# A planned eight-core decoder step: state chain from VectorE to GpSimd, attention in halves, store queue by time

### What does this kernel compute?

```python
# layer 0: x += concat(A, B) @ w_out_ab
s = q @ k.T * scale + bias              # 128 queries against own and previous block
p = softmax(concat([s, sink]))[..., :-1]; A = p @ v
B = gelu(u) * (W_s @ layernorm(gelu(v)) + b)
# layer 1: HGRN2, per head
f = lb + (1 - lb) * sigmoid(fl); kk = 1 - f
S_t = diag(f_t) S_{t-1} + kk_t i_t^T;   o_t = S_t^T q_t
x += (rms(o) * sigmoid(g)) @ w_out_c
# both layers
x += (silu(rms(x) @ w_gate) * (rms(x) @ w_up)) @ w_down
```

### Which lines change?

Layer 1: each link of the state chain becomes a product and a sum on GpSimd, through the state buffer; k, and the samples' f, become affine functions on ScalarE. Attention: the units of scores and outputs are split by key-value group, with two banks and one bank each. Planning: `SLACK` is reduced, a table `LEAD` shifts the places per kind, some needs get a lag, several durations are changed. SyncE's queue becomes a list of errands with times of their own.

```diff
-SLACK = dict(pe=0.12, act=0.05, dve=0.05, pool=0.05)
+SLACK = dict(pe=0.02, act=0.02, dve=0.05, pool=0.02)
+LEAD = dict(AT1=-0.022, AT2=0.236, AT3=-0.082, ..., SSZ=-0.04, VG=-0.012)
...
-                start, u, where = min((x for x in found if x[0] <= first), key=lambda x: x[1].vt)
+                start, u, where = min((x for x in found if x[0] <= first), key=lambda x: x[1].vt + LEAD.get(x[1].k, 0.0))
...
-                x.ready = max(x.ready, end + LAT[n])
+                x.ready = max(x.ready, end + LAT[n] + x.lags.get(u, 0.0))
...
-            seq.append(Unit("AT1", st, [("pe", 0.9), ("act", 2.4), ("dve", 0.7)], 4, blk=b, mixer=m))
+            seq += [Unit("AT1", st, [("pe", 0.44), ("act", 1.25), ("dve", 1.0)], 2, blk=b, q=g, mixer=m) for g in range(2)]
...
-        h1 = [Unit("HS1", st, [("pe", 0.07 * nf), ("dve", 0.2 + 0.14 * nf + 0.35 * nf), ("act", 0.4 * nf)], ...
+        h1 = [Unit("HS1", st, [("pe", 0.07 * nf), ("dve", 0.2 + 0.14 * nf), ("pool", 0.2 + 0.95 * nf), ("act", 0.4 * nf)], ...
...
-    turns["sp"] = sorted(units + [t for t in dict.fromkeys(t for u in units for t in u.w) if t.keeper], key=lambda x: x.landing if x.k == "TILE" else x.end)
+def errands(kinds):
+    for t in dict.fromkeys(t for k in kinds for u in kinds[k] for t in u.w):
+        if t.keeper:
+            out.append(Errand("KEEP", t.landing, t))
...
+    for u in kinds["D"] + kinds["DS"]:
+        if u.layer == 1 and u.ends:
+            out.append(Errand("Y", u.end, u))
+            if u.blk in (2, 3, 4):
+                out.append(Errand("ROW", max(u.end + 10.0, g.end if u.blk > 2 else 0.0), u, u.blk + 12))
...
+    return sorted(out, key=lambda x: x.t)
...
# ScalarE, unit HF, after its tanh (VectorE's part of HF goes)
+                    e.activation(out=km(u.h)[:, 0:width], in_=th(u.h)[:, 0:width], func=AF.Identity, scale=pp[:, 16 + u.h:17 + u.h], bias=pp[:, 8 + u.h:9 + u.h]).then_inc(km_done, 1)
...
# VectorE, unit HS1
-                    for i in range(nf):
-                        e.scalar_tensor_tensor(out=Sst[:, u.h, :] if i == nf - 1 else rr[...], in0=rr[...] if i else Sst[:, u.h, :], scalar=s[:, 16 + nf + i:17 + nf + i],
-                                               in1=rr[:, i * 128:(i + 1) * 128], op0=ALU.mult, op1=ALU.add)...
# GpSimd, unit HS1
+                    for i in range(nf):
+                        before = rr[:, (i - 1) * 128:i * 128] if i else Sst[:, u.h, :]
+                        e.tensor_tensor(out=Sst[:, u.h, :], in0=before, in1=s[:, 16 + nf + i:17 + nf + i].broadcast_to([128, 128]), op=ALU.mult).then_inc(pool_own, 1)
+                        own += 1
+                        e.wait_ge(pool_own, own)
+                        e.tensor_tensor(out=Sst[:, u.h, :] if i == nf - 1 else rr[:, i * 128:(i + 1) * 128], in0=Sst[:, u.h, :], in1=rr[:, i * 128:(i + 1) * 128], op=ALU.add)...
```

More of the change, by code:

```diff
@@ L186, in __init__ @@
         self.bk, self.no, self.vt = [], 0, 0.0
-        self.needs, self.behind, self.keeps, self.gives, self.end, self.row = [], [], False, [], None, 0.0
+        self.needs, self.lags, self.behind, self.keeps, self.gives, self.end, self.row = [], {}, [], False, [], None, 0.0
         self.starts, self.chunk, self.three, self.vno = [], None, None, 0
@@ L213, in norm_units @@
     else:
-        three = (Unit("N1", st, [("act", 1.15), ("pool", 1.2)], blk=blk, gain=gain), Unit("NH", st, [("act", 1.05)], blk=blk, gain=gain),
+        three = (Unit("N1", st, [("act", 1.3), ("pool", 1.0)], blk=blk, gain=gain), Unit("NH", st, [("act", 1.2)], blk=blk, gain=gain),
                  Unit("N2", st, [("pe", 0.47), ("dve", 1.25)], 1, blk=blk, gain=gain))
@@ L243, in l0_units @@
         if b - 1 in full:
-            seq.append(Unit("AT2", st, [("pe", 0.6), ("dve", 2.2)], 2, blk=b - 1, mixer=m))
+            seq += [Unit("AT2", st, [("pe", 0.28), ("dve", 1.0)], 1, blk=b - 1, q=g, mixer=m) for g in range(2)]
         seq.append(Unit("QK2", st, [("pe", 0.32 if f else 0.07), ("act", 1.1 if f else 0.6)], 1, blk=b, mixer=m))
@@ L255, in l0_units @@
         seq.append(ga.pop(0))
-    seq.append(Unit("AT2", st, [("pe", 0.6), ("dve", 2.2)], 2, blk=full[-1], mixer=m))
+    seq += [Unit("AT2", st, [("pe", 0.28), ("dve", 1.0)], 1, blk=full[-1], q=g, mixer=m) for g in range(2)]
     if st.samples:
@@ L290, in l1_units @@
         nt = len(tiles(0, width))
-        hf = [Unit("HF", st, [("pe", MM(8 * nt, width / nt)), ("act", ex + 0.2), ("dve", 0.4)], nt, [wf], h=2 * p + hh, p=p, norms=[n2[b] for b in st.body] if p == 0 else [], mixer=m) for hh in range(2)]
+        hf = [Unit("HF", st, [("pe", MM(8 * nt, width / nt)), ("act", 2 * ex + 0.1 * nt + (0.5 if st.samples else 0.1))], nt, [wf], h=2 * p + hh, p=p, norms=[n2[b] for b in st.body] if p == 0 else [], mixer=m) for hh in range(2)]
         vg = {c: [Unit("VG", st, [("pe", 8 * 4 * 0.11 if g[0] == SB else MM(8 * len(g), 256)), ("act", 0.6)], 1, [wt], grp=g, p=p, c=c, norms=[n2[b] for b in g] if p == 0 else [], mixer=m)
@@ L432, in link @@
                 n += kinds["O"][0:1]
+                u.lags[kinds["O"][0]] = 6.0 + 2.0 * (u.blk - 5)
             if u.src is None and st is STAGES[2]:
@@ L435, in link @@
             if u.src is None and st is STAGES[3]:
-                n += kinds["GXS"]
+                n += kinds["GXS"] if u.blk == 15 else []
+                x = next(x for x in kinds["D"] if x.layer == 1 and x.ends and x.blk == min(u.blk - 12, 4))
+                n.append(x)
+                u.lags[x] = 22.0
         elif u.k in ("NH", "N2", "SNH", "SN2"):
@@ L474, in link @@
         elif u.k == "GXS":
-            n += kinds["GVS"] + get("GX", st=st) + [x for x in kinds["D"] if x.layer == 1 and x.ends and x.blk in (3, 4)]
+            x = next(x for x in kinds["D"] if x.layer == 1 and x.ends and x.blk == 4)
+            n += kinds["GVS"] + get("GX", st=st) + [x]
+            u.lags[x] = 22.0
         elif u.k == "GWS":
@@ L504, in link @@
         elif u.k == "SSQ":
-            n += get("SSA", h=u.h) + get("HK", st=st, h=u.h)
+            n += get("SSA", h=u.h) + get("HK", st=st, h=u.h) + back(u, "SSQ", 4)
+            for x in back(u, "SSQ", 4):
+                u.lags[x] = 20.0
         elif u.k == "SSY":
@@ new lines, in errands @@
+def errands(kinds):
+    out, one = [], lambda k, **kw: next(u for u in kinds[k] if all({"blk": u.blk, "gain": u.gain, "layer": u.layer, "ends": u.ends, "h": u.h}[x] == y for x, y in kw.items()))
+    for t in dict.fromkeys(t for k in kinds for u in kinds[k] for t in u.w):
+        if t.keeper:
+            out.append(Errand("KEEP", t.landing, t))
+    first = [u for u in kinds["GU"] if u.j == 0 and u.lo == u.st.sl((u.st.body if u.layer == 0 else u.st.out)[0]).start]
+    c0 = first[2].starts[0]
+    o0 = kinds["O"][0]
+    out.append(Errand("ROW", o0.w[1].landing, o0, 5))
+    out.append(Errand("ROW", o0.w[1].landing, o0, 6))
+    for blk in (7, 8, 9):
+        out.append(Errand("ROW", max(o0.w[1].landing, kinds["WS"][0].end, kinds["TB"][1].end) + 0.01, o0, blk))
+    out.append(Errand("ROWS", c0))
+    for blk in (10, 11):
+        out.append(Errand("ROW", c0 + 0.1, None, blk))
+    for blk, u in ((12, one("NH", blk=0, gain=0)), (13, one("NH", blk=1, gain=2))):
+        out.append(Errand("ROW", max(c0 + 0.2, u.end), u, blk))
+    for i, u in enumerate(first[6:8]):
+        out.append(Errand("CACHE", u.end + 3.0, u, i))
+    q = kinds["QNS"][0]
+    out.append(Errand("NEW", q.end, q))
+    out.append(Errand("VROW", max(q.end, kinds["QKT"][0].w[1].landing), kinds["QKT"][0]))
+    g = kinds["GXS"][0]
+    out.append(Errand("GVS", g.end))
+    for u in kinds["D"] + kinds["DS"]:
+        if u.layer == 1 and u.ends:
+            out.append(Errand("Y", u.end, u))
+            if u.blk == 3:
+                out.append(Errand("W0", u.end + 10.0))
+            if u.blk in (4, 6):
+                out.append(Errand("LN", u.end + 10.0, u, u.blk))
+            if u.blk in (2, 3, 4):
+                out.append(Errand("ROW", max(u.end + 10.0, g.end if u.blk > 2 else 0.0), u, u.blk + 12))
+            if u.blk == 4:
+                out.append(Errand("ROW", u.end, None, 17))
+    out.append(Errand("NK", one("QN", blk=LAST).end))
+    out.append(Errand("GL", one("GX", blk=LAST).end))
+    s0 = min(u.starts[0] for u in kinds["HF"] if u.st.samples)
+    for u in kinds["SSQ"]:
+        out.append(Errand("STATE", s0 if u.no < 4 else kinds["SSQ"][u.no - 4].end + 10.0, u, u.no))
+        out.append(Errand("STATED", u.end, u, u.no))
+    for u in kinds["HS1"]:
+        if LAST in u.st.body:
+            out.append(Errand("SP", u.end, u))
+    return sorted(out, key=lambda x: x.t)
@@ L694, in build_program @@
     turns = plan(units)
+    turns["sp"] = errands(kinds)
     es = ExitStack()
@@ L950, in pe @@
                             e.wait_ge(*freed(x.bk[0]))
-                    for i, (g, kb) in enumerate(((0, 0), (0, 1), (1, 0), (1, 1))):
-                        b = u.bk[i]
+                    for kb, b in enumerate(u.bk):
```

(175 more changed lines are left out.)

60 lines of the change are left out of this document (27 added, 33 removed).

### What did one profiled run look like?

How to read it: one execution, slowest core, us unless ns; L and a number is a source line. 1 busy time by engine, 2 the same in 40 slices (tenths; PEclk the granted TensorE clock), 3 DMA queues, 4 the chain that set the end, 5 groups by cost and what they waited for, 6 DMA issues and landing times.

```text
span 1758.8 us, 35802 instructions; the slowest of 8 cores (1747.2 to 1758.8 us)
## 1 busy us (share of the span) xinstructions
PE 1613.2 (92%) x11831; PEld 988.1 (56%) x11831; DVE 955.6 (54%) x1939; ACT 709.5 (40%) x1335; POOL 445.1 (25%) x760
## 2 busy tenths in 40 slices
PE   4689999989998999997999999988788899999998
PEld 2345445656656666564465757554455367676443
DVE  3654544655545775653444555465655547655333
ACT  4755233543345673742034513353333256443100
POOL 3432232112221222420422232222322321212110
PEclk9899999999999999998999999997999899999999
DMA  9848899968979779688596989975567355463742
GB/s 201 167 59 124 138 175 184 163 99 135 209 146 178 133 139 196 111 223 180 167 223 162 172 206 174 225 136 139 142 162 161 127 156 146 110 171 101 250 153 81
DMA packets 77999, 278.17 MB, mean 158 GB/s; under 512 B 8848, under 2 KB 10544, under 8 KB 77792
## 3 DMA queue, kind: packets, MB, share of 16 engines
q0 software_dynamic: 56544, 204.50, 61.7%
q1 hardware_dynamic: 21280, 71.39, 11.7%
HBM read 368.60 MB, written 50.36 MB: 238 GB/s over the span
## 4 chain that ended last, share of the span: by engine, by line
PE 75%; DVE 9%; issue 6%; ACT 3%; POOL 3%; DMA 3%; DVEq 0%; SPq 0%; ACTq 0%; POOLq 0%
PE bank L834 63%; PE bank L1042 5%; DVE tf L1519 2%; PE bank L868 1%; DMA wt<-wall 1%; DVE tf L1557 1%; POOL wt L1661 1%; PE bank L954 1%; DMA wsc<-wt 1%; ACT hb L1149 1%; POOL qst L1647 1%; DVE tf L1504 1%; DVE hT L1345 1%; PE bank L1049 1%; DVE sm L1511 1%
## 5 line engine op out<-in xcount | busy, mean ns | idle before, releaser
L834 PE MATMUL bank<-hT,wt 128*128 128x264 bf16 (+3 forms) x5184 | 843.3, 319 | 6.8 <-DVE ft L1350 4.3
L834 PEld LDWEIGHTS bank<-hT,wt 128*128 128x128 bf16 x5184 | 507.6, 99 | 290.3 <-issue 24.7
L834 PE MATMUL bank<-wt,af 128*128 128x512 bf16 x1452 | 331.2, 381 | 2.6 <-DVE af L1355 2.3
L1661 POOL DMA_DIRECT2D wt<-wall x272 | 150.7, 558 | 675.4 <-PE bank L834 519.2
L1154 ACT ACTIVATE ft<-bank 128x320 f32<-128x320 f32 (+3 forms) x264 | 122.6, 464 | 368.8 <-PE bank L834 367.9
L1350 DVE SCALAR_TENSOR_TENSOR ft<-ft,bank 128x320 f32<-128x320 f32 (+3 forms) x264 | 137.4, 520 | 180.1 <-ACT ft L1154 179.2
L834 PEld LDWEIGHTS bank<-wt,af 128*128 128x128 bf16 x1452 | 139.9, 98 | 162.2 <-issue 7.8
L1360 DVE SCALAR_TENSOR_TENSOR X<-bank,X 128x512 f32<-128x512 f32 x132 | 91.1, 690 | 162.7 <-PE bank L834 162.7
L1355 DVE TENSOR_TENSOR af<-ft,bank 128x320 bf16<-128x320 f32 (+3 forms) x264 | 138.4, 524 | 53.1 <-DVE ft L1350 37.0
L1661 POOL DMA_DIRECT2D wt<-wsc x124 | 68.5, 553 | 288.1 <-PE bank L834 206.8
L1042 PE MATMUL bank<-wt,hT 128*128 128x256 bf16 x1056 | 129.9, 277 | 1.8 <-DVE hT L1345 1.6
(11 more groups left out here) (223 smaller groups left out, 1531.6 us busy)
## 6 DMA issues: line engine op xcount, KB each, us to landing
wt<-wall POOLq DMA_DIRECT2D x252, 512.0 KB, 10.8
wt<-wsc POOLq DMA_DIRECT2D x112, 512.0 KB, 5.3
wsc<-wt SPq DMA_DIRECT2D x52, 512.0 KB, 9.6
X<-xin SPq DMA_DIRECT2D x18, 512.0 KB, 10.2
y<-X SPq DMA_DIRECT2D x16, 512.0 KB, 4.3
X<-sin SPq DMA_DIRECT2D x16, 512.0 KB, 7.3
sts<-X SPq DMA_DIRECT2D x16, 512.0 KB, 4.0
wt<-wall POOLq DMA_DIRECT2D x20, 384.0 KB, 10.9
```

The source lines that it names most:

```text
L834: i = e.matmul(out, lhsT=lhs(k), rhs=rhs(k), start=(k == 0), stop=(k == nk - 1))
L1661: e.dma_start(out=W[:, u.slot, 0:u.cols], in_=src).then_inc(w_in[u.slot], 16)
```

### How fast was the old version?

| | |
|---|---|
| time, median of 3 | 1759.46 us (1758.93 to 1759.89) |
| profiled execution, its time and span | 1760.67 us, span 1758.8 us |
| spans of the eight cores | 1747.2 to 1758.8 us |
| TensorE busy | 1613.2 us (92%) |
| VectorE, ScalarE, GpSimd busy | 955.6, 709.5, 445.1 us |
| TensorE on the chain that ended last | 75% |

### What was expected?

TensorE, busy 1613.2 of 1758.8 us, sets the time; about 9 us (late tile), 8 (VectorE waits) and 5 (clock), less 4 (longer chains, weight loads), take 18 us off: 1742 us, range 1720 to 1764.

### Did it help?

Slower: a run takes 2.2% more time than it did.

The changed kernel takes 1797.37 us (1795.63 to 1800.22, four runs) against 1759.46 us: 1.0217 times as long, interval 1.0197 to 1.0237, so 38 us slower. In one later pair of experiments the granted clock of one die was pulled down; there, spans of the other die's cores are compared.

A forecast was written before the change was run, and what follows sets the result against it.

The forecast's parts named there:

- The other head and the feed-forward matmuls can cover: Layer 1's state chain on GpSimd: other work can hide its growth; longer chains and delayed weight loads cost 4 us.
- The length of the chain: One head's chain of four blocks, moved to GpSimd, grows from 1.5 us to 2.4 to 4 us.
- The late weight tile, 9 us: TensorE's 9.3 us wait for one weight tile: a SyncE queue by time should remove it; about 9 us with its like.
- Waits on VectorE, 8 us: TensorE's 21.2 us of waits for layer-1 output that VectorE finishes late: relieving VectorE's queue wins 8 us.
- The clock, 5 us: TensorE's granted clock rises in the stretches that have less idle time, winning some 5 us.
- The gain of the whole, 18 us: The whole kernel: gains less costs take 18 us off, giving 1742 us; chance of faster 0.72.
- The strongest way to the other side: GpSimd's chains delay weight loads and states; TensorE loses 0.4 us in each of 32 heads, 13 us: 1772 us; slower 0.17.

### Why was the prediction wrong?

The prediction was 1742 us and faster; the kernel took 1797.37 us and was 2.2% slower. The main cause is the place of one wait. Each link of the state chain is now a product and a sum, and the product is written into the buffer of the old state. ScalarE still has to copy that state, so the wait for its copy moved from ahead of the last link to ahead of the first. ScalarE makes the copy at the head of its own step, and the plan places that step after the chain's planned end. In 24 of the 32 heads and stages the chain therefore had to wait for ScalarE's turn and ScalarE then for the whole chain (GpSimd stood idle for it in 22 of them, 134.1 us in all), and TensorE waited 61.3 us in all for the scaled states, against 4.6 us before. With the products in another buffer and the wait back at the last link, in the same order of work, the kernel took 1705.25 us, 92 us less; with the products in that other buffer and the wait ahead of the first link, it took 1823.83 us with one die's clock pulled down, and the four cores of the other die, at 0.962 to 0.966, spanned 1785.8 to 1793.1 us, against 1786.3 to 1796.7 us in the changed kernel.

Core 0, whose span is 85 us shorter with the late wait, shows where the time went. TensorE's idle time is 1787.3 - 1622.6 = 164.7 us in the changed kernel and 1702.1 - 1599.3 = 102.8 us with the late wait: 62 us, of which its wait for the scaled states is 53 us (61.2 against 8.6). The other 23 us of that core's span are TensorE's busy time, at a mean granted clock of 0.964 against 0.982. Idle stretches cost twice here: at 540 to 720 us, where TensorE was busy 139.4 of 180 us, the granted clock was 0.88, so TensorE spent part of the time at the lower of its levels, 1.2 GHz; with the late wait the same stretch was busy for 168.1 us, at a clock of 1.00.

Point by point:

- **"The other head and the feed-forward matmuls can cover" the longer chain.** This is the step that failed. The chain was priced by its length alone, and longer chains and delayed weight loads together stood at 4 us in the sum; no wait ahead of the first link was reckoned with. The chain started when ScalarE reached its turn, and while it ran ScalarE stood still, 142.1 us in all against 55.6 us before, with the feed-forward work's activations behind it in the same queue. An order that is fixed when the program is built cannot step around that. Instead of 4 us, the early wait alone cost 92 us.
- **The length of the chain.** Four blocks were estimated at 2.4 to 4 us. A product took 0.40 us and a sum 0.46 us, with about 0.14 us between them, so a link is 1.14 us and four are 4.6 us. The size was off, but this is not the cause: with the wait in its place these links gave 1705.25 us, and the one fused instruction of 0.35 us on VectorE gave 1725.02 us. The Trainium skill (GPSIMD Engine Reference, section Engine selection) sends elementwise products and sums to VectorE because GpSimd is about twice as slow when there are two inputs. The work is slower on GpSimd here too, 0.40 and 0.46 us against 0.35 us for the fused pair, but with the wait at the last link on either engine the kernel was faster by 20 us with the chain on GpSimd, so for this kernel the measurement decides otherwise.
- **The plan's error.** The plan took 0.95 us for a link of 1.14 us. With 1.15 us in the plan the kernel took 1792.0 us and TensorE still waited 65.3 us for the states: worth 5 to 9 us of the loss.
- **The late weight tile, 9 us.** Right as far as the trace goes: that wait of TensorE was 9.3 us and is gone (no core waits more than 0.7 us for a weight tile in the changed kernel). That the new store queue did it was not tried by itself.
- **Waits on VectorE, 8 us.** Right in kind and too small: TensorE's wait for the late layer-1 output fell from 21.2 to 5.8 us. It was 18.5 us with the chain left on VectorE, and 9.0 us with the chain on GpSimd and the late wait, so most of this relief comes from the chain's leaving VectorE.
- **The clock, 5 us.** It was to rise with less idle time and did the opposite: core 0 had 0.969 before, 0.964 in the changed kernel, and 0.982 with the late wait.
- **The gain of the whole, 18 us.** Everything but the chain, with the chain left on VectorE, gave 1725.02 against 1762.77 us, 38 us; the chain on GpSimd with the late wait gave 20 us more, 58 in all. So the gain without the early wait was put too low, by a factor of about three. How the 38 us divide among the halved attention, the store queue, k on ScalarE and the leads was not tried.
- **The strongest way to the other side.** It named weight loads and states held up by GpSimd's chains, at 0.4 us a head and 13 us in all. The weight loads were not it, as the missing waits for weight tiles show. With the states the place was right and the size was not: TensorE waited 61.3 us there in 19 waits, up to 7.4 us each.

The Trainium skill (Perfetto Trace Analysis, section Identifying Performance Opportunities) says that the same gap repeating on the engine that should be saturated can mean that memory is lacking for the next tile. The trace agrees in part: 19 waits stand at the same line of TensorE, and a buffer that nobody still had to read is what let the wait go back to the last link, after which 8.7 us were left. The other buffer alone, with the wait left early, changed nothing (61.2 us).

### What carries over to other kernels?

When an intermediate result is put into a buffer that another engine still reads, ask which wait moves with it and how far forward; a wait moved from the last link of a chain to the first makes the whole chain as late as the other engine's turn. In a kernel with an order fixed ahead, look where the releasing instruction stands in its own engine's queue: if it is the first instruction of a step planned after the chain, the two engines run one behind the other and everything queued behind either is late. A slower engine off the critical path can still be the better place for a chain, and a run in which the wait alone is moved tells a misplaced wait from an engine that is too slow.

### What had not been expected of the hardware

The price of the wait depended on the engine that carried the chain: 92 us with links of 1.14 us on GpSimd, some 24 us with links of about 0.46 us (start to start) on VectorE. The length of a link and the other work in the engine's queue changed together, so how this difference divides is open. GpSimd's 128-column product at 0.40 us was far above a quarter of its 512-column one (1.07 us, a quarter is 0.27 us), so by an estimate from these two (0.40 = a + b and 1.07 = a + 4b) some 0.18 us of each does not scale with the columns.
